# Compression weights loaded in an earlier phase, and eight PE transposes skipped for experts of at most 128 tokens

### What is the reference?

```python
xn = rmsnorm(x, ln1_g)
r, k, v, q, kc, vc, ks, vs, kw, vw, gl = split(xn @ w_in)
y_rw  = rwkv7_mix(...)                    # delta-rule state, 8 heads x 64
# sparse attention: among its parts, the compression of keys and values
blocks = t[:, blk_idx] + pe_i             # 63 blocks of 32 tokens, stride 16
hid = gelu(einsum('bnlkd,ldf->bnkf', blocks, w1_i))   # w1_i: 32 x 64 x 256, i = keys, values
cmp = einsum('bnkf,fd->bnkd', hid, w2_i)
...
x = x + concat(y_rw, y_nsa) @ w_out
h = rmsnorm(x, ln2_g)                     # 32 experts, top 4 of them for each token
u = h[tok] @ moe_w1[e] + b1[e]            # 1024 -> 2048
act = glu * sigmoid(1.702 * glu) * (lin + 1)
y = act @ moe_w2[e] + b2[e]               # 1024 -> 1024, scaled by the gate, added at tok
```

### Which lines change?

The two loads of `nsa_cmp_w1` are issued in the projection phase, into `T["yT"]`, and the compression phase reads its weights there; its own `c_W1` buffer goes. In the first expert pass, the body for 128 columns tests `following` before the second turn. If the next expert is of a wider class the eight transposes are done as before; if not, the two waits and the signal `turned1` are kept and the transposes are left out. The other bodies are unchanged.

```diff
+            def turn_second(n, N):
+                if N > P:
+                    turn(n, 1, True)
+                    return
+                with pe.If(known(following) > 0):
+                    turn(n, 1, True)
+                    pe.nop()
+                with pe.Else():
+                    pe.wait_ge(q["hT_copy"], n + 1)
+                    pe.wait_ge(q["gathered1"], 16 * n + 16)
+                    pe.sem_inc(q["turned1"], 1)
+                    pe.nop()
...
                     if c == 1 and ahead:
-                        turn(n + 1, 1, True)
+                        turn_second(n + 1, N)
...
 # nsa_project_phase, SyncE, behind the loads of gain, cos and sin
+            for i in range(2):
+                sp.dma_start(T["yT"][:, 4 * i:4 * i + 4, :].rearrange("p a b -> p (a b)").rearrange("p (m f) -> p m f", m=16),
+                             T["nsa_cmp_w1"][0, i].rearrange("(m two) d f -> (two d) m f", two=2)).then_inc(q["p_w"], 16)
+            sp.wait_ge(q["p_w"], 16 * 2)
...
 # compress_phase
-        W1 = sb("c_W1", [P, 2, 16, CMP_H])
+        W1 = T["yT"][:, :, :].rearrange("p a b -> p (a b)").rearrange("p (i m f) -> p i m f", i=2, m=16)
...
             for i in range(2):
-                sp.dma_start(W1[:, i, :, :], T["nsa_cmp_w1"][0, i].rearrange("(m two) d f -> (two d) m f", two=2)).then_inc(q["c_w"], 16)
                 sp.dma_start(W2[:, i, :, :], T["nsa_cmp_w2"][0, i].rearrange("(c p) d -> p c d", p=P)).then_inc(q["c_w"], 16)
...
-            pe.wait_ge(q["c_w"], 16 * 6)
+            pe.wait_ge(q["c_w"], 16 * 4)
```

More of the change, by code:

```diff
@@ L567, in wide @@
                 down(n, N, ahead)
+            known = lambda r: pe.snap(r, min_val=0, max_val=len(WIDTHS))
             def group(n, e, j, count, ahead):
@@ L580, in _ @@
             width, following = pe.alloc_register(tag + "width"), pe.alloc_register(tag + "following")
-            known = lambda r: pe.snap(r, min_val=0, max_val=len(WIDTHS))
             pe.reg_load(width, T["turns"][0:1, 0, 0:1])
@@ L900, in nsa_project_phase @@
         PT = pb("p_PT", [P, 4, BANK])
-        q = sems(nc, ctx, "p_c p_mm p_eva p_evd p_sum p_sq p_dve p_n p_r p_tp p_out p_gate p_gl")
+        q = sems(nc, ctx, "p_c p_mm p_eva p_evd p_sum p_sq p_dve p_n p_r p_tp p_out p_gate p_gl p_w")
         block = ctx.enter_context(nc.Block())
```

### Where does the old version spend its time?

How to read it: one execution, slowest core, us unless ns; L and a number is a source line. 1 busy time by engine, 2 the same in 40 slices (tenths; PEclk the granted TensorE clock), 3 DMA queues, 4 the chain that set the end, 5 groups by cost and what they waited for, 6 DMA issues and landing times. The chain is left out here.

```text
span 3495.3 us, 54553 instructions
## 1 busy us (share of the span) xinstructions
PE 3130.6 (90%) x20773; PEld 2560.2 (73%) x20774; DVE 1681.7 (48%) x3884; ACT 701.4 (20%) x1489; POOL 343.6 (10%) x467
## 2 busy tenths in 40 slices
PE   7967999898989899879769999999999999999995
PEld 4545444346757475664469999999999999999985
DVE  3414877425464646444744544444444444443321
ACT  2213554312222222211211111111111111111000
POOL 0000000002112020210211000000110111010100
PEclk9985999999889898879879999999999999999998
DMA  3010000100000000006169999899899998887741
GB/s 115 0 50 12 1 1 1 33 18 1 19 1 1 19 1 19 1 34 237 49 219 301 305 303 299 287 299 300 275 289 304 300 292 272 285 265 246 240 139 29
DMA packets 389401, 512.26 MB, mean 147 GB/s; under 512 B 20472, under 2 KB 300696, under 8 KB 389272
## 3 DMA queue, kind: packets, MB, share of 16 engines
q1 hardware_dynamic: 368984, 441.21, 38.3%
q0 software_dynamic: 18848, 64.53, 7.1%
q10 hardware_dynamic: 1440, 4.74, 0.4%
HBM read 472.39 MB, written 38.04 MB: 146 GB/s over the span
## 5 line engine op out<-in xcount | busy, mean ns | idle before, releaser
L517 PE MATMUL x_PU<-x_hT,w 128*128 128x128 f32 (+5 forms) x8192 | 1016.1, 287 | 38.7 <-issue 38.7
L517 PEld LDWEIGHTS x_PU<-x_hT,w 128*128 128x128 f32 x8192 | 1002.5, 193 | 53.3 <-issue 46.3
L550 PE MATMUL x_PY<-x_act_T,x_w 128*128 128x128 f32 (+5 forms) x4096 | 519.4, 285 | 0.0
L550 PEld LDWEIGHTS x_PY<-x_act_T,x_w 128*128 128x128 f32 x4096 | 502.8, 191 | 3.1
L658 DVE TENSOR_SCALAR x_glu<-x_PU,x_bias 128x256 f32<-128x256 f32 x256 | 123.8, 484 | 527.3 <-PE x_PU L517 527.3
L630 ACT ACTIVATE x_sig<-x_glu 128x256 f32<-128x256 f32 x256 | 106.7, 417 | 1324.7 <-DVE x_glu L658 1324.7
L675 DVE TENSOR_SCALAR x_yT<-x_PY,x_bias 128x256 f32<-128x256 f32 x256 | 112.2, 480 | 382.1 <-PE x_PY L550 382.1
L731 POOL DMA_INDIRECT out_rows<-x_ysb,x_idx_out x54 | 86.9, 1610 | 1406.5 <-DVE x_ysb L687 1283.8
L1694 PE MATMUL f_PX<-xnT,f_W 128*128 128x512 f32 x384 | 171.3, 605 | 5.6 <-DMA f_W<-in_w_in 5.6
L1694 PEld LDWEIGHTS f_PX<-xnT,f_W 128*128 128x128 f32 x384 | 74.3, 195 | 99.7 <-issue 93.3
L921 PE MATMUL p_PP<-w_nsa,xnT 128*128 128x512 f32 (+1 forms) x384 | 141.7, 529 | 3.0 <-ACT gates L962 1.5
(11 more groups left out here) (932 smaller groups left out, 4218.7 us busy)
## 6 DMA issues: line engine op xcount, KB each, us to landing
w<-in_moe_w SPq DMA_DIRECT2D x256, 1024.0 KB, 7.7
x_w<-in_moe_w SPq DMA_DIRECT2D x64, 2048.0 KB, 7.7
f_W<-in_w_in SPq DMA_DIRECT2D x12, 512.0 KB
w_nsa<-in_w_in SPq DMA_DIRECT2D x8, 652.0 KB, 13.4
yT<-in_x SPq DMA_DIRECT2D x8, 512.0 KB, 6.7
c_W<-in_nsa_cmp_w SPq DMA_DIRECT2D x2, 2048.0 KB
wout<-in_w_out SPq DMA_DIRECT2D x8, 512.0 KB, 10.7
x<-in_x ACTq DMA_DIRECT2D x8, 512.0 KB
```

What stands on the lines that cost most here:

```text
L517: last = nc.tensor.matmul(PU[:, c % 4, side, 0:N], w1[c // 2][:, k, side, (c % 2) * P:(c % 2 + 1) * P], hT[:, k, 0:N], start=(k == 0), sto ...
L550: last = nc.tensor.matmul(PY[:, pair % 2, c % 2, 0:N], w2[c // 4][:, k, (c % 4) * P:(c % 4 + 1) * P], act_T[:, k, 0:N], start=(k == 0), st ...
```

### What were the times without the change?

| | before |
|---|---|
| time, median of 3 | 3494.13 us |
| profiled execution, its own time | 3497.14 us |
| its span | 3495.3 us |
| PE busy | 3130.6 us (90%) |
| PEld busy | 2560.2 us (73%) |
| DVE busy | 1681.7 us (48%) |
| ACT busy | 701.4 us (20%) |
| POOL busy | 343.6 us (10%) |

### What was expected?

The prediction took TensorE to set the pace at both changed places. Its sum was 3494.1 - 9.5 (wait ahead of compression) - 8 (skipped turns, net) = 3476.5 us, with a range of 3469 to 3485.

### Did it help?

Change in run time: -0.83%.

The kernel after takes 3466.7 us (median of 4 runs, 3462.49 to 3468.75), the kernel before 3494.56 us in the same comparison (3493.32 to 3498.53). The ratio is 0.9917 with a 95% interval of 0.9900 to 0.9934: 27.9 us less, against the 17.6 us that were forecast.

The account below looks back on a forecast made before the run.

Parts of the forecast that it names:

- which waits and which work go: Ahead of compression, 4 MB of transfer goes from before the small loads; in narrow experts 1 to 13, the second turn's second half.
- the wait ahead of compression: TensorE's idle 21.4 us between projections and compression shrinks by 9 to 11 us, taken as -9.5 us.
- 0.25 us for each test and jump: In narrow experts, estimated cost replacing each skipped 0.87 us of transposes; 13 x 0.62 = 8 us net saved.
- The strongest way to the other side: At each skip PE fetches instructions anew, losing 3.2 us, 42 us for 13; kernel near 3527 us; chance of slower 0.04.

### Why the time ended below the range

**The main cause.** The kernel is 27.9 us faster (23 to 35 by the interval), and two independent savings on TensorE's path make up most of it. With the weights' loads moved alone it was 15.2 us faster; with the turns skipped alone 12.7 us; the sum is 27.9. By the traces, the small loads that release compression no longer queue behind 4 MB, which starts TensorE at 209.5 instead of 221.8 us (12.3 us), and thirteen skips save 0.88 us each (11.5 us). About 24 us of the 27.9 are accounted for by this; the 4 us left are less than the noise of the medians.

**Right: which waits and which work go.** The forecast said that the first load's time stays, that 4 MB of transfer goes from ahead of the small loads, and that the moved loads hide behind the projections. They do: the projections' last turns start at 197.0 us against 197.1 before. It said that the second turn can go for experts 1 to 13, and 104 transposes are gone. It said that an expert's time on PE shrinks with the work taken out, as PE waits for no weight load there: the narrow experts stand 46.4 us apart, 47.2 before.

**Wrong in size: the wait ahead of compression, 9.5 us forecast.** The step that failed is the estimate that the four small loads would be issued until about 210 us and land at 211 to 213. No row stood behind the 4 us of issue. In the kernel before, one small load had stood 6.14 us in the issue behind transfers of 2 MB. Alone, the four take 2.2 us to issue, until 207.9, and TensorE starts 1.7 us behind that, within the 1 to 3 us that were forecast for the landing. So the issue holds 2.1 of the 2.8 us that the term was short. With half of the transfer moved the start came 6.4 us earlier, so the wait goes with the bytes.

**Wrong: 0.25 us for each test and jump.** It was read off the loop's end, which has 0.47 us of idle time but also another wait. In the middle of a run of matmuls the jump shows no idle time at all: 64 records in 7.35 us, and the experts 0.88 us closer together than before, all that a turn of eight transposes takes. The whole 11.5 us came, not 8. The Trainium skill, in "Advanced Engine Details and Errata" under Control Flow Timing, has about 108 ns for a compare-and-branch, an estimate of 1.4 us for thirteen if it were on the path. The trace doesn't show even that. The likely reading is that the jump runs while matmuls issued earlier are still at work; no run tests it.

**The strongest way to the other side didn't happen.** It was a new fetch of instructions at each jump, 4.08 us as at the step into the next class. Nothing of the kind is in the trace at the jumps. The idle time stays where TensorE enters the body of another class: 4.09 us at the step to 136 columns, 4.08 before, and 2.55 to 7.05 us at the four later ones.

**Missing: the clock of a phase that the change doesn't touch.** Attention takes 409.3 instead of 415.3 us in the profiled executions; the forecast put this at nothing. Five of these 6 us are in two of its sixteen steps, the third and the fourth. In the kernel before they run at 1.2 GHz up to about 342 us, with PE busy for 39.1 of 39.5 us. In the kernel after the clock is at 2.4 GHz from about 308, but for 6 us from 318. The split is sharp over ten traces, one for each kernel that was run. In the five kernels whose compression starts as before, attention takes 414.9 to 415.3 us and the low clock ends 70 us behind attention's first matmul; in the five where it starts 6 to 13 us earlier, it ends 46 to 51 us behind that matmul, and attention takes 408.3 to 409.4 us (412.8 in one with much added work). Moving only the place of the weights left attention at 415.1 us, so the addresses are not the cause.

That the low clock makes these steps longer is read from the rows: the same work, PE without a gap, at half the clock. It was not isolated in these two steps. Two pairs of runs filled TensorE's idle time ahead of them, and the clock was high for a part of that time but fell again 3 to 4 us behind the last added transposes. They come nearest in the step just before: there the clock stood at 0.99 instead of 0.50, and the step took 13.1 instead of 14.9 us with 34 more transposes in it, though the filling had made the step ahead of it 2.7 us longer. What decides when the clock rises stays open. No run moved attention's start without moving the loads, so the earlier start and the moved loads are not told apart. It also stays open how many of the unprofiled runs have the short form. Their medians show about half of it: the loads alone brought 15.2 us, where 12.3 for the earlier start and 6 for attention would make 18, and half of the loads 9.2 us, where the same two shares would make 12.

**The range.** It had no term for the clock. The terms with their right sizes give 3494.1 - 12.3 - 11.5 = 3470.3 us, just inside. The time ended 3.6 us below that. In the profiled executions attention's gain less what the clock took back at one class step, 6.0 - 2.8 us, is of that size, but so is the noise, and the match may be luck.

### What carries over to other kernels?

A small load that releases a phase is priced without the large ones that stood ahead of it in its queue: both its issue and its landing shrink. A branch in the middle of a long run of matmuls is priced from a place like it, not from a loop's end, where waits are mixed in. When a change shifts a phase by some microseconds, compare the granted clock step by step in the phases that it doesn't touch, and widen the range by what one stretch at the low clock costs there.

### What did the runs show of the hardware?

- TensorE can be fully busy for a long stretch and stay at its low level: 31.67 of 32 us busy at a granted clock of 0.50, from 308 to 340 us in the kernel before with its idle time filled, and 31.45 of 32 us in the next such run. The first had been low since about 286 us, the second had stood at 0.99 from 292 to 308. In both, as without any filling, the rise came between 340 and 344 us.
- Of the kernel before, 26 runs in one comparison lie between 3486.0 and 3498.9 us, a spread of 12.9 us with the same code. The time goes with the mean granted clock of the run, 0.934 in the two shortest and 0.929 to 0.930 in the four longest. A difference of 5 us between two kernels needs many runs, or a stage by stage comparison.
- A register test with a jump over eight transposes costs TensorE no visible idle time when matmuls stand on both sides of it: 64 matmul records across it take 7.35 us in one run, and experts stand 46.35 us apart, 47.2 with the turn.
- Four small loads alone on their queue were issued within 2.2 us, and the matmul that waited for them started 1.7 us later. With one load of 2 MB among them the two figures were 4.5 and 5.2 us, with two such loads 10.6 and 5.3 us.
